# Five edits between the deltanet branch and the expert stage: channel-wise gate jobs, gate weights loaded during attention, per-token norms by transposes, a mask fused with its maximum, dummy matmuls

**Trace summary.** The page is one execution under the profiler, slowest core; times in us unless marked ns, Lnnn a source line. Parts: engine busy times, 40 slices in busy tenths (PEclk is TensorE's granted clock), DMA queues, the critical chain, the costliest instruction groups (busy, mean ns, idle before and its releaser), DMA issues. The chain is left out here.

```text
span 5962.9 us, 70049 instructions
## 1 busy us (share of the span) xinstructions
PE 5125.3 (86%) x24724; PEld 3488.9 (59%) x24724; DVE 3372.0 (57%) x7435; ACT 2137.7 (36%) x5664; POOL 2060.3 (35%) x1844
## 2 busy tenths in 40 slices
PE   7978898988888888888778788889888888888887
PEld 6767887984444444444277678889844444444432
DVE  3365553127676667676534556521376766676665
ACT  3231233114444444444331311331244444444443
POOL 2123430214444444444321234202144444444443
PEclk9888998999999999999988889989999999999999
DMA  4310011229999999999833100122399999999998
GB/s 143 121 45 8 1 44 57 75 86 419 421 421 420 414 417 417 417 412 418 364 125 121 45 8 1 44 66 66 109 421 421 421 420 416 414 416 418 408 421 359
DMA packets 320093, 1526.29 MB, mean 256 GB/s; under 512 B 36051, under 2 KB 133027, under 8 KB 153589
## 3 DMA queue, kind: packets, MB, share of 16 engines
q0 software_dynamic: 185792, 1343.45, 54.5%
q1 hardware_dynamic: 131284, 176.16, 8.8%
q10 hardware_dynamic: 2656, 2.11, 0.1%
HBM read 1516.56 MB, written 5.05 MB: 255 GB/s over the span
## 5 line engine op out<-in xcount | busy, mean ns | idle before, releaser
L2211 PE MATMUL pb<-x_ring,x_diags 128*128 128x512 f32 x5120 | 2528.6, 617 | 451.3 <-ACT x_diags L2100 450.1
L2007 DVE CUSTOM_DVE_ANT_0 x_ring<-x_ring,h 128x1024 f32<-128x1024 f32 x1280 | 1567.9, 1225 | 978.5 <-DMA x_ring<-in_p_uv,x_idx 972.6
L1952 POOL DMA_INDIRECT x_ring<-in_p_uv,x_idx x1280 | 1390.5, 1086 | 1887.8 <-PE pb L2211 1734.1
L2211 PEld LDWEIGHTS pb<-x_ring,x_diags 128*128 128x128 f32 x5120 | 874.5, 190 | 1342.7 <-ACT x_diags L2100 717.6
L2092 ACT ACTIVATE x_dots<-x_dots 128x1 f32<-128x1 f32 x1280 | 259.2, 203 | 1647.7 <-DVE x_dots L2007 1646.7
L2180 PEld LDWEIGHTS pb<-h2T,Wq 128*128 128x128 f32 x2560 | 464.6, 192 | 517.7 <-issue 515.8
L2100 ACT ACTIVATE x_diags<-identity,x_coefs 128x128 f32<-128x128 f32 x1280 | 513.9, 401 | 41.9
L2180 PE MATMUL pb<-h2T,Wq 128*128 128x128 f32 x2560 | 475.9, 276 | 1.4 <-ACT h2T L2117 1.4
L254 PE MATMUL pb<-e_Whi,hS_hi 128*128 128x256 f32 x1280 | 381.9, 298 | 38.2 <-DVE e_Wlo L1837 38.2
L2096 ACT ACTIVATE x_coefs<-x_dots,x_fv 128x1 f32<-128x1 f32 x1280 | 376.8, 294 | 42.1 <-DVE x_fv L2014 0.5
L255 PE MATMUL pb<-e_Wlo,hS_hi 128*128 128x256 f32 x1280 | 359.1, 281 | 0.0
(11 more groups left out here) (410 smaller groups left out, 8048.9 us busy)
## 6 DMA issues: line engine op xcount, KB each, us to landing
adaW<-in_ada_w SPq DMA_DIRECT2D x40, 1024.0 KB, 10.2
e_Wg<-in_w_in SPq DMA_DIRECT2D x24, 1024.0 KB, 6.1
x_ring<-in_p_uv,x_idx POOLq DMA_INDIRECT x1280, 15.2
m_W<-in_w_in SPq DMA_DIRECT2D x16, 1024.0 KB, 5.4
Wq<-in_p_wq SPq DMA_DIRECT2D x8, 2048.0 KB, 17.4
g_W<-in_w_in SPq DMA_DIRECT2D x10, 1024.0 KB, 5.7
yT<-in_ada_w SPq DMA_DIRECT2D x8, 1024.0 KB, 5.4
a_W<-in_w_in SPq DMA_DIRECT2D x8, 1024.0 KB, 6.0
```

The lines of the kernel that those rows point to most:

```text
L1952: G.indirect_dma_start(ring[:, n % RING, :], None, table, bass.IndirectOffsetOnAxis(ap=idx[:, i % LIVE, s:s + 1], axis=0)).then_inc(row_in ...
L2007: V.tensor_tensor_reduce(out=ring[:, n % RING, 0:DM], in0=ring[:, n % RING, 0:DM], in1=h2[:, t, :], scale=1.0, scalar=0.0, op0=ALU.mult, o ...
L2211: last = mm(pb[2 * (t % 2) + j][:, :], diag[:, n % DRING, :], ring[:, n % RING, DM + 512 * j:DM + 512 * j + 512], start=(h == 0 and s == 0 ...
```

**Starting point.**

| | before |
|---|---|
| median of 3 runs | 5968.06 us (5964.17 to 5973.18) |
| profiled execution: its time, its span | 5964.51 us, 5962.9 us |
| PE busy | 5125.3 us (86%) |
| DVE busy | 3372.0 us (57%) |
| ACT busy | 2137.7 us (36%) |
| POOL busy | 2060.3 us (35%) |
| mean granted TensorE clock | 0.951 of full speed |
| chain that ended last | DMA 19%, PE 4%, DVE 2%, ACT 2% of the span |

**Task.**

```python
q = _l2n(q) * (G_DH ** -0.5)          # deltanet branch: each token's q and k of each of 4 heads,
k = _l2n(k)                           # divided by its length over 128 channels
...
s = concat([s_loc, s_ctx], -1)        # attention branch: masked scores, softmax with a sink
m = jnp.maximum(jnp.max(s, -1, keepdims=True), sk)
p = jnp.exp(s - m)
...
g_m, g_g, g_a = jnp.split(jax.nn.sigmoid(gates), 3, -1)     # gates = h @ w_in[:, O_GATE:]
merged = g_m * (y_m @ p['w_br_m']) + g_g * (y_g @ p['w_br_g']) + g_a * (y_a @ p['w_br_a'])
x = x + gt1 * (merged @ p['w_out'])
h2 = _rms(x, p['norm2_g']) * (1 + sc2) + sh2
x = x + gt2 * _peer(h2, ...)
```

**Change tried.** Five parts. (1) The merge's gate and branch products swap their operands: weights are stationary, 320 tokens stream, so a chunk has 4 jobs (2 groups of 128 channels by 2 halves of the tokens) and the sum of gated branches is by channel; the transposes of the merged rows are gone, and the split into high and low parts runs by channel group, with the first output job waiting for one group at a time. (2) The first chunk's gate and branch weights are loaded during attention, GpSimd makes the high part there, and attention and merge are one stage with one clearing of semaphores. (3) Deltanet's norms: each tile of q, k and v is transposed to token layout, squared (ACT), summed along the row (DVE), scaled, and q and k are transposed back. (4) In attention, scaling, mask and row maximum are one DVE instruction for tiles 1 to 4. (5) Six matmuls of 512 columns whose result is not used stand at the start of TensorE's list in the two later projections and the expert stage.

```diff
             stage_deltanet(l, g_O)
-            stage_attention(l, g_O)
-        with stage():
-            stage_merge(l)
+            with ExitStack() as ahead:
+                stage_merge(l, *stage_attention(l, g_O, ahead))
             stage_peer(l)
...
+        def warm(bank, n):
+            for _ in range(n):
+                mm(pb[bank][:, :], ident, x[:, 0, 0:512], start=True, stop=True)
...
             @block.tensor
             def _(pe):
+                if base:
+                    warm(7, 6)
                 if "tensor" in beside:
                     beside["tensor"](pe)
...
+            right = lambda name, shape, dt=f32: ahead.enter_context(nc.sbuf_tensor(name, shape, dt, side="right"))
+            W0, Wr0 = right("e_Wg0", [P, KD, CW]), right("e_Wr0", [P, 4, CW])
+            W0hi = right("e_Whi0", [P, KD, CW], f32r)
+            merge_sems = e_w, e_wb, e_hi, e_lo = [[sem(f"e_{n}{i}") for i in range(2)] for n in ("gate_w_in", "branch_w_in")] + [sem("e_w_hi"), sem("e_w_lo")]
             with nc.Block() as block:
                 @block.sync
                 def _(sp):
                     sp.dma_start(amask[:, :], A["consts"][:, COFF["amask"][0]:COFF["amask"][0] + 896]).then_inc(a_mask_in, 16)
+                    sp.dma_start(W0[:, :, :], dram_cols(A["w_in"], l, O_GATE, CW)).then_inc(e_w[0], 16)
+                    sp.dma_start(Wr0[:, :, :], A["w_br_m"][l, :, 0:CW].rearrange("(k p) n -> p k n", p=P)).then_inc(e_wb[0], 16)
                     sp.wait_ge(a_mask_in, 16)
+
+                @block.gpsimd
+                def _(pool):
+                    pool.wait_ge(e_w[0], 16)
+                    G.tensor_copy(W0hi[:, :, :], W0[:, :, :]).then_inc(e_hi, 1)
+                    pool.wait_ge(e_hi, 1)
...
                             i = 8 * t + h
                             dve.wait_ge(a_sc, i + 1)
                             if t:
-                                V.scalar_tensor_tensor(out=sc[:, b, h, 0:nk[t]], in0=pb[i % 4][:, 0:nk[t]], scalar=A_SCALE,
-                                                       in1=amask[:, mask_at[t]:mask_at[t] + nk[t]], op0=ALU.mult, op1=ALU.add).then_inc(a_msk, 1)
+                                V.tensor_tensor_reduce(out=sc[:, b, h, 0:nk[t]], in0=pb[i % 4][:, 0:nk[t]], in1=amask[:, mask_at[t]:mask_at[t] + nk[t]],
+                                                       scale=A_SCALE, scalar=-3.0e38, op0=ALU.add, op1=ALU.max,
+                                                       accum_out=mx[:, b, 0, h:h + 1]).then_inc(a_msk, 1)
                             else:
                                 V.tensor_scalar(sc[:, b, h, 0:nk[t]], pb[i % 4][:, 0:nk[t]], A_SCALE, None, ALU.mult).then_inc(a_msk, 1)
                         dve.wait_ge(a_msk, 8 * t + 8)
-                        link(V.tensor_reduce(mx[:, b, 0, :], sc[:, b, :, 0:nk[t]], AX.X, ALU.max))
+                        if not t:
+                            link(V.tensor_reduce(mx[:, b, 0, :], sc[:, b, :, 0:nk[t]], AX.X, ALU.max))
...
+            sq = sb(cst, "g_sq", [P, 2, 2, 512])
+            qn = sb(cst, "g_qn", [P, 2, 512])
+            ms = sb(cst, "g_ms", [P, NT, 2, 4])
+            tiles_of = lambda first, t: qkv[:, first:first + 4, t * P:(t + 1) * P]
+            raw_k, raw_q, raw_v = pb[0:2], pb[2:4], pb[4:6]
             with nc.Block() as block:
...
+                @block.tensor
+                def _(pe):
+                    def to_tokens(t):
+                        for first, bank, done, freed in ((4, raw_k[t % 2], g_ktr, g_kn), (0, raw_q[t % 2], g_qtr, g_qn), (8, raw_v[t % 2], g_vtr, g_vte)):
+                            if t >= 2:
+                                pe.wait_ge(freed, t - 1)
+                            for h in range(4):
+                                last = tr(bank[:, h * P:(h + 1) * P], qkv[:, first + h, t * P:(t + 1) * P], ident)
+                            last.then_inc(done, 1)
+
+                    def to_channels(t):
+                        for src, bank, ready, done, freed in ((kt[:, t, :], pb[6], g_kn, g_kbk, g_kch), (qn[:, t % 2, :], pb[7], g_qn, g_qbk, g_qch)):
+                            pe.wait_ge(ready, t + 1)
+                            if t:
+                                pe.wait_ge(freed, t)
+                            for h in range(4):
+                                last = tr(bank[:, h * P:(h + 1) * P], src[:, h * P:(h + 1) * P], ident)
+                            last.then_inc(done, 1)
+
+                    to_tokens(0)
+                    to_tokens(1)
+                    for t in range(NT):
+                        if t + 2 < NT:
+                            to_tokens(t + 2)
+                        to_channels(t)
 
                 @block.scalar
                 def _(act):
...
+                    def q_back(t):
+                        act.wait_ge(g_qbk, t + 1)
+                        S.activation(tiles_of(0, t), v4(pb[7][:, :]), ACT.Copy).then_inc(g_qch, 1)
+
+                    for t in range(NT):
+                        for j, (bank, done) in enumerate(((raw_k[t % 2], g_ktr), (raw_q[t % 2], g_qtr))):
+                            act.wait_ge(done, t + 1)
+                            if t >= 2:
+                                act.wait_ge(g_ss, 2 * (t - 2) + j + 1)
+                            S.activation(sq[:, t % 2, j, :], bank[:, :], ACT.Square).then_inc(g_sq, 1)
+                        act.wait_ge(g_ms, t + 1)
+                        S.activation(ms[:, t, :, :], ms[:, t, :, :], ACT.Sqrt).then_inc(g_sr, 1)
+                        act.wait_ge(g_vtr, t + 1)
+                        S.activation(vt[:, t, :], raw_v[t % 2][:, :], ACT.Copy).then_inc(g_vte, 1)
+                        if t:
+                            q_back(t - 1)
+                    q_back(NT - 1)
 
                 @block.vector
                 def _(dve):
...
+                    link = chain("dve", dve)
+                    def k_back(t):
+                        dve.wait_ge(g_kbk, t + 1)
+                        V.tensor_copy(tiles_of(4, t), v4(pb[6][:, :])).then_inc(g_kch, 1)
+
+                    for t in range(NT):
+                        for j in range(2):
+                            dve.wait_ge(g_sq, 2 * t + j + 1)
+                            V.tensor_reduce(ms[:, t, j, :], sq[:, t % 2, j, :].rearrange("p (h e) -> p h e", h=4), AX.X, ALU.add).then_inc(g_ss, 1)
+                        dve.wait_ge(g_ss, 2 * t + 2)
+                        link(V.tensor_scalar(ms[:, t, 0, :], ms[:, t, 0, :], EPS, None, ALU.add))
+                        V.tensor_scalar(ms[:, t, 1, :], ms[:, t, 1, :], float(DH), DH * EPS, ALU.mult, ALU.add).then_inc(g_ms, 1)
+                        if t:
+                            k_back(t - 1)
+                        dve.wait_ge(g_sr, t + 1)
+                        link(V.reciprocal(ms[:, t, :, :], ms[:, t, :, :]))
+                        for j, (out, bank, done) in enumerate(((kt[:, t, :], raw_k[t % 2], g_kn), (qn[:, t % 2, :], raw_q[t % 2], g_qn))):
+                            if j and t >= 2:
+                                dve.wait_ge(g_qbk, t - 1)
+                            V.tensor_tensor(v4(out), v4(bank[:, :]), ms[:, t, j, :, None].to_broadcast([P, 4, DH]), ALU.mult).then_inc(done, 1)
+                    k_back(NT - 1)
...
+        mg = sb(st, "mg", [P, KD, TOK])
+        Wg = [W0, sb(st, "e_Wg1", [P, KD, CW])]
+        Ws = [[W0hi, sb(st, "e_Wlo0", [P, KD, CW], f32r)], [sb(st, f"e_W{part}1", [P, KD, CW], f32r) for part in ("hi", "lo")]]
+        Wr = [Wr0, sb(st, "e_Wr1", [P, 4, CW])]
         gt = sb(st, "e_gt", [P, 2, DM])
-        sg = sb(st, "e_sg", [P, 4, CW])
+        sg = sb(st, "e_sg", [P, 4, 320])
+        PARTS = [(c, o, w) for c in range(2) for o, w in HALVES]
+        NJ = len(PARTS)
...
                 for n in range(NG3):
                     pe.wait_ge(e_lo, n + 1)
                     pe.wait_ge(e_wb[n % 2], 16 * (n // 2 + 1))
-                    for t in range(NT):
-                        i = NT * n + t
-                        ts = slice(t * P, (t + 1) * P)
+                    for j, (c, o, w) in enumerate(PARTS):
+                        i = NJ * n + j
+                        cs = slice(c * P, (c + 1) * P)
                         if i >= 2:
                             pe.wait_ge(e_sg, i - 1)
-                        product(pb[2 * (i % 2)][:, 0:CW], lambda a, k: hS[a][:, k, ts], lambda a, k: Ws[n % 2][a][:, k, :], KD).then_inc(e_g, 1)
+                        product(pb[2 * (i % 2)][:, 0:w], lambda a, k: Ws[n % 2][a][:, k, cs], lambda a, k: hS[a][:, k, o:o + w], KD).then_inc(e_g, 1)
                         if i >= 2:
                             pe.wait_ge(e_pr, i - 1)
                         for k in range(4):
-                            last = mm(pb[2 * (i % 2) + 1][:, 0:CW], yT[n // QB][:, k, ts], Wr[n % 2][:, k, :], start=(k == 0), stop=(k == 3))
```

(98 more changed lines are left out.)

6 lines of the change are left out of this document (3 added, 3 removed).

**Estimate beforehand.** It took stages to run one after another, so savings move the kernel's end once per layer, with VectorE pacing the new norms. Terms summed to 31 us per layer, 62 us in all, hence 5906 us, range 5882 to 5932.

**Outcome.** The kernel now needs 1.0% less time.

The changed kernel takes 5908.48 us (median of 4 runs, 5905.99 to 5914.02), the kernel before 5970.62 us in 4 runs beside it; the ratio is 0.9899, 95% interval 0.9881 to 0.9916. So 62 us are gone, about 1%. The span of the profiled executions goes from 5962.9 to 5905.6 us, 57.3 us.

The account below looks back on a forecast made before the run.

Parts of the forecast that it names:

- Stages run one after another: Where the change acts, whatever ends sooner moves the end of the kernel, once per layer; sum 31 us per layer.
- Norms, 15 us saved per layer: Deltanet's norm block: 43.1 us become 28 us, VectorE setting the pace at some 4.6 us per tile; 15 us saved.
- about 1 us of small operations and waits: Norm block, per tile: VectorE's time besides two row sums, one copy back and two multiplies at 0.69 us each.
- Merge's entry, 15.5 us: Start of the merge: VectorE's 16.42 us idle goes, only the 2.29 us operation remains; 15.5 us go.
- Semaphores cleared behind the merge, 5 us back: Merge's exit: clearing of earlier stages' semaphores moves there; 5.36 us of idle VectorE grows by 5 us, net 10.5 us.
- Fewer and wider jobs in the merge, 1 us: Merge's gate jobs: time goes by columns, 48 jobs of 5.68 us are 272 us against 273 us; 1 us saved.
- The merged rows' transposes replaced by eight splits, 0.5 us: Merge: the turn is replaced by eight splits of 640 elements, paced by VectorE; about 0.5 us more saved.
- Row maximum fused with the mask, 1 us: Attention: the fused maximum is mostly hidden behind ScalarE and TensorE; 1 us saved.
- Dummy matmuls that raise the clock, 3 us: Dummies run while weights land and raise the clock for first jobs; 3 us saved.

**Why the prediction was right, and which terms were not.**

The prediction was 5906 us, the measured time 5908.48 us. The main cause of the 62 us is that two stretches of each layer, in which the engines mostly waited, got shorter: the division of deltanet's q and k by their lengths, done in token layout (put into the kernel before alone it gave 34.5 us), and the merge's entry, whose first gate weights are now loaded during attention (alone, 16.2 us). Together that is 50.7 of 62 us. The dummy matmuls, the fused maximum and the channel-wise jobs share the rest; the time of each alone is below what such runs resolve.

**Stages run one after another, so a saving moves the end once per layer.** Held: the stretches between the same events of the two traces add up to 29.7 and 31.6 us per layer, predicted 31.

**Norms, 15 us saved per layer.** Right in mechanism, mis-sized: 20.8 and 21.4 us went. The block was forecast at 28 us, from 4.6 us for each of five tiles (its own terms, five operations of 0.69 us and 1 us, make 4.45) and 5 us of head and tail; it took 22.3 us, with 3.75 us per tile and 3.5 us of head and tail. VectorE set the pace, as forecast (busy for 3.87 of 4.0 us in the middle of the block): two row sums of 1.27 us together, one copy and two multiplies of 0.69 us each are 3.3 us of it. The "about 1 us of small operations and waits" was 0.4 us.

**A term that was missing: the chunk loop behind the norms got longer,** by 3.7 and 2.4 us. With the norms alone the loop took 314.6 and 316.2 us for 310.9; in every kernel with the new norms it took 313.1 to 316.2 us, in every one without them 310.9 to 311.0. VectorE's work in it is unchanged, and TensorE needs 284.7 us for what took 280.4, at a granted clock of 0.53 of full speed over the first 20 us where it was 0.74. In the old block the low clock fell for a part into the norms themselves, where narrow matmuls and transposes took 43 us at a mean clock of 0.64; the new block runs at a high clock, and the low one lasts about 18 us into the loop instead of 11. The same two matmuls, 10.6 us into the loop, took 2.07 us for 1.38, and a hundred matmuls into the loop TensorE was 2.0 us behind; some 70 us into it another 1.6 us went the same way. What sets the moments at which the clock falls is not shown.

**Merge's entry, 15.5 us.** Right: 16.1 and 15.3 us. Of the old 17.1 us, 9.0 us were the clearing of semaphores between attention and merge, and most of the rest the load of the weights and their high part.

**Semaphores cleared behind the merge, 5 us back.** Right in mechanism, too small: 7.8 and 7.1 us came back. Before, 109 semaphores took 9.0 us between attention and merge, and 18 took 2.1 us behind the merge; 128 in one place took 10.2 us. With each cleared twice the exit was 9.4 us longer in layer 0 and 8.5 in layer 1, so the cost is 0.066 to 0.073 us for each, and putting two stages together moves it and saves only the fixed part, under 1 us. What the early loading really gains is the load and its conversion, some 8 us per layer. With the early weights alone, half of the gain came back at the exit.

**Fewer and wider jobs in the merge, 1 us.** Right: matmul time goes by columns. 48 jobs of 5.67 us (24 f32r and 4 f32 matmuls of 320 columns) are 272 us, 60 jobs of 4.55 us were 273 us. Measured, the stretch with all gate jobs took 277.4 and 276.6 us for 277.4 and 277.5: whatever a wider job saves beside its columns is next to nothing here. With jobs by token, and the transposes of the merged rows that belong to them, put back into the changed kernel, merge and output took 1.2 and 1.6 us longer per layer.

**The merged rows' transposes replaced by eight splits, 0.5 us.** From the last gated product to the last output product 1.3 and 0.4 us went. Three of the eight such stretches with the splits in the traces took 59.4 us, 3.4 us less than before, and the other five 61.5 or 62.4: in the short ones an output job took 2.72 us, in the changed kernel's trace 2.83, at a granted clock of 1.00 in both. Why is not shown.

**Row maximum fused with the mask, 1 us.** At most that: VectorE is busy 32.2 us instead of 46.4 us in layer 0's attention, but attention from first mask to last copy took 76.6 and 76.7 us, before 76.4 and 76.7. With mask and maximum apart again it took 77.1 and 76.7 us, and VectorE waited 25.2 us for TensorE ahead of its output rows instead of 39.4: the work fell into a wait.

**Dummy matmuls that raise the clock, 3 us.** The two projections got 1.3 to 3.1 us shorter each; the start of the expert stage got 0.8 us longer on average. There the dummies make the transposes of the keys faster (1.97 us for 3.68), but TensorE then waits 3.78 us for the next weights, the clock is at 0.50 again, and the first 32 products take 5.26 us for 3.81. Without the dummies the kernel took 5909.99 us, so the net gain isn't resolved.

The total came out within 3 us partly by luck, because errors of both signs met: the norms gave 6 us per layer more than forecast, the loop took 3 us back and the exit 2.4 us more than forecast. The total alone would not have told.

**What to carry to other kernels.**

Cut both traces at the same events and add up the stretches: only so are terms of opposite sign seen. Look first for work that every engine waits for: here a load and its conversion at a stage's entry, and a reduction over partitions by narrow matmuls, gave 50.7 of the 62 us, and wider matmuls with the same number of columns next to nothing. What is merged into one stage still has to be cleaned up: each semaphore cost 0.066 to 0.073 us of clearing on the path. Matmuls that only raise the clock gave 2.6 us ahead of deltanet's first job, and nothing ahead of a wait of 3.78 us in the expert stage.

**What the runs showed of the hardware.**

A clearing of a semaphore by GpSimd cost 0.069 to 0.073 us in layer 0 and 0.063 to 0.067 us in layer 1, from 18 to 256 of them in a row; with what stands around them, 128 cost 10.2 us, as much as the load of a weight chunk (6.0 us) and its two conversions (1.9 and 2.3 us).

TensorE's clock rose during f32 transposes alone and stayed up. Windows of the changed kernel's norm block in layer 0, in which TensorE runs nothing but transposes, after 6 us of idleness (us, then busy us and number of instructions of PE, PEld, DVE, ACT and POOL, granted clock, DMA share, GB/s):

```profile
431.60:433.60 2.00, 1.90 (x9) 1.93 (x10) 0.14 (x1) 0.60 (x1) 0.00 (x0) 0.50 0.00 0
433.60:436.20 2.60, 2.60 (x17) 2.44 (x15) 1.90 (x6) 2.49 (x5) 0.00 (x0) 0.67 0.00 0
436.20:440.00 3.80, 2.64 (x21) 2.15 (x20) 3.67 (x9) 2.07 (x6) 0.00 (x0) 1.00 0.00 0
...
448.00:452.20 4.20, 1.78 (x12) 1.25 (x12) 4.10 (x9) 1.82 (x5) 0.00 (x0) 1.00 0.00 0
```

The granted clock is 0.50 of full speed at first, the lower of the two levels (1.2 GHz), then 0.67 on average, and 1.00 (2.4 GHz) from 436.2 to 452.2 us, with PE busy for 69% and at the end for 42% of the time. In layer 1 it rose from 0.50 to 1.00 in the same block and stayed there for 16 us. The Trainium skill, page "TensorE: Matmul & The Clock Gate", section "Part 4: PE-mode transpose", says that the full clock does not engage for transposes in that mode; by this trace, with f32 data, it does. (The rows do not name the mode; they are the kernel's transpose calls, and each left one matmul record where the six f32 dummies left twelve.) At the low clock ten weight loads took 1.93 us, so by an estimate from that row a tile with 20 transposes would take TensorE 3.9 us, a little more than the 3.75 us in which the block now does one.

The maximum fused with the mask runs as one custom VectorE instruction at the price of the plain one (620 ns against 615 ns mean of 384 and 512 columns) plus a read of the accumulator of about 83 ns per head, where the separate maximum took 3353 ns for eight heads of 384, 419 ns per head.
